# Order of three small pieces of work beside the matrix products: GLA norm signalled per bank, GLA exponentials and logs at earlier places, dilated quotient ahead of the rotary operations

## What was changed

The two semaphores' counts follow the signals: the norm of a GLA head is signalled after the second and after the fourth token block, where it was signalled once, and TensorE waits for one bank of the head before, ahead of refilling that bank. ScalarE's four exponentials of the GLA gate stand ahead of the weight split of unit 5 instead of behind it. VectorE's four logs stand ahead of the evacuation of unit 6 and follow ScalarE's logarithms one by one. In the dilated mixer VectorE's reciprocal and quotient stand ahead of the slot's early unit (its rotary operations) instead of behind it.

```diff
-        EXP_AT, LN_AT, LOG_AT = (5, 1), (6, 0), (6, 1)
+        EXP_AT, LN_AT, LOG_AT = (5, 0), (6, 0), (6, 0)
...
                         last = nc.scalar.activation(gla_normal(h)[:, b * GLA_DV:(b + 1) * GLA_DV],
                                                     banks[b // 2][:, c0:c0 + GLA_DV], ACT.Identity,
                                                     scale=sm_y[:, i], bias=shift[:, i])
-                    last.then_inc(gla_normed, 1)
+                        if b % 2:
+                            last.then_inc(gla_normed, 1)
...
-                units(True)
                 if n in DIL_ON:
                     qb = DIL_ON[n]
                     at = slice(8 * (qb % 2), 8 * (qb % 2) + DIL_H)
...
                                             ALU.mult).then_inc(dil_normed, 1)
+                units(True)
                 if n in DIL_OUT_SLOT:
...
-                pe.wait_ge(gla_normed, GLA_H)
+                pe.wait_ge(gla_normed, 2 * GLA_H)
                 pe.wait_ge(state_ready, 7 * GLA_H)
...
                     if h == 0:
                         pe.wait_ge(b_used, GLA_H)
-                    ge(pe, gla_normed, h)
+                if h:
+                    pe.wait_ge(gla_normed, 2 * (h - 1) + i + 1)
                 for b in (2 * i, 2 * i + 1):
...
-                pe.wait_ge(gla_normed, h + 1)
+                pe.wait_ge(gla_normed, 2 * (h + 1))
                 if h == 0:
```

## The computation

```python
# dilated attention (three patterns, softmax over all three together), 8 heads of 64
q, k = rotary(q), rotary(k)
p = exp(s - m);  l = sum(p);  o = (p @ v) / l

# gated linear attention (GLA), 4 heads, key width 128, value width 256, chunks of 64
log_a = log_sigmoid(a_low @ w_a2 + b_a) / 16
b = cumsum(log_a)                       # within a chunk
q_t, k_t = q * exp(b), k * exp(-b)
inner = where(causal, q_t @ k_t.T, 0) @ v
cross = q_t @ state                     # state carried from chunk to chunk
o = head_norm(inner + cross)            # (o - mean) * rsqrt(var + eps), per head and token
y = (o * silu(r)) @ w_out
```

## Baseline

| what | value |
| --- | --- |
| time, median of 3 (range) | 3294.4 us (3293.23 to 3295.99) |
| time of the profiled execution | 3294.42 us |
| span of its trace | 3292.6 us |
| TensorE matmul busy | 3229.7 us (98%) |
| TensorE in the chain that ended last | 91% |
| VectorE, ScalarE, GpSimd busy | 38%, 35%, 49% |
| mean granted TensorE clock | 0.999 |

### Profiler output for the unedited kernel

How to read it: one execution, slowest core, us unless ns; L and a number is a source line. 1 busy time by engine, 2 the same in 40 slices (tenths; PEclk the granted TensorE clock), 3 DMA queues, 4 the chain that set the end, 5 groups by cost and what they waited for, 6 DMA issues and landing times.

```text
span 3292.6 us, 42998 instructions
## 1 busy us (share of the span) xinstructions
PE 3229.7 (98%) x15492; PEld 2629.1 (80%) x15492; DVE 1244.9 (38%) x2057; ACT 1161.1 (35%) x1838; POOL 1616.0 (49%) x841
## 2 busy tenths in 40 slices
PE   8999999999999999999999999999999999999998
PEld 6668888786688887888888778888888887688887
DVE  4743124557431245411444242124311443331134
ACT  4653222456532224422333432222322333332222
POOL 5536444665364446644465245444544453354444
PEclk9999999999999999999999999999999999999999
DMA  4112222221122222322222112222222221122221
GB/s 154 52 45 103 96 98 99 84 100 52 45 103 97 98 98 84 120 98 98 96 90 85 57 64 102 96 96 96 99 96 99 98 96 65 65 90 96 99 99 64
DMA packets 82396, 293.80 MB, mean 89 GB/s; under 512 B 9035, under 2 KB 11467, under 8 KB 82028
## 3 DMA queue, kind: packets, MB, share of 16 engines
q1 hardware_dynamic: 80944, 286.06, 25.0%
q10 hardware_dynamic: 1340, 6.23, 0.5%
HBM read 290.15 MB, written 2.10 MB: 89 GB/s over the span
## 4 chain that ended last, share of the span: by engine, by line
PE 91%; POOL 3%; DVE 3%; issue 2%; ACT 1%; DMA 0%; SPq 0%; DVEq 0%; POOLq 0%; ACTq 0%
PE bank L2073 28%; PE bank L2074 28%; PE bank L2075 28%; POOL w_lo L604 1%; PE bank L2566 1%; PE bank L2546 1%; PE bank L2653 1%; POOL diag L739 1%; PE bank L2408 0%; PE bank L2688 0%; PE bank L2368 0%; PE bank L2386 0%; POOL big L674 0%; PE bank L2086 0%; PE bank L2838 0%
## 5 line engine op out<-in xcount | busy, mean ns | idle before, releaser
L604 POOL TENSOR_TENSOR w_lo<-w_raw,w_hi 128x1024 fp32r<-128x1024 f32 (+1 forms) x541 | 1308.3, 2422 | 1426.8 <-ACT w_hi L835 1379.5
L2073 PE MATMUL bank<-mvh,w_hi 128*128 128x512 f32 (+1 forms) x4464 | 1715.5, 384 | 23.2 <-DVE mvl L1361 14.7
L2075 PE MATMUL bank<-mvh,w_lo 128*128 128x512 f32 (+1 forms) x4464 | 1692.7, 379 | 0.0
L2074 PE MATMUL bank<-mvl,w_hi 128*128 128x512 f32 (+1 forms) x4464 | 1691.9, 379 | 0.0
L835 ACT ACTIVATE w_hi<-w_raw 128x1024 fp32r<-128x1024 f32 x537 | 568.3, 1060 | 1733.8 <-PE bank L2075 1720.2
L2073 PEld LDWEIGHTS bank<-mvh,w_hi 128*128 128x128 f32 x4464 | 840.1, 188 | 215.0 <-issue 44.8
L2075 PEld LDWEIGHTS bank<-mvh,w_lo 128*128 128x128 f32 x4464 | 840.0, 188 | 159.8
L2074 PEld LDWEIGHTS bank<-mvl,w_hi 128*128 128x128 f32 x4464 | 840.8, 188 | 150.4 <-issue 0.2
L1470 DVE TENSOR_TENSOR scr<-bank,rstd_b 128x512 f32<-128x512 f32 x264 | 181.4, 691 | 994.4 <-PE bank L2075 990.5
L1487 DVE TENSOR_TENSOR mvl<-big,mvh 128x512 fp32r<-128x512 f32 x132 | 270.1, 2056 | 346.6 <-ACT mvh L969 346.6
L739 POOL TENSOR_TENSOR diag<-diag,scr 128x256 f32<-128x256 f32 (+1 forms) x146 | 162.2, 1111 | 19.0 <-ACT scr L853 3.0
(11 more groups left out here) (211 smaller groups left out, 1622.8 us busy)
## 6 DMA issues: line engine op xcount, KB each, us to landing
w_raw<-in_weights SPq DMA_DIRECT2D x537, 512.0 KB, 3.2
x<-in_x SPq DMA_DIRECT2D x8, 256.0 KB, 8.5
out_y<-y SPq DMA_DIRECT2D x8, 256.0 KB, 2.2
tab<-in_dist ACTq DMA_DIRECT2D x2, 640.0 KB
tab<-in_gmlp ACTq DMA_DIRECT2D x2, 640.0 KB
tab<-in_ret_dil ACTq DMA_DIRECT2D x1, 1280.0 KB
y<-in_p ACTq DMA_DIRECT2D x2, 512.0 KB, 3.4
y<-in_rotary ACTq DMA_DIRECT2D x1, 1024.0 KB
```

The costliest lines, as they stand in the source:

```text
L604: last = nc.gpsimd.tensor_tensor(w_lo[:, slot, at], w_raw[:, slot, at], w_hi[:, slot, at].bitcast(F32), ALU.subtract)
L2073: nc.tensor.matmul(bank[:, at], hi, mvh[:, k, at], start=first, stop=False, skip_group_check=again)
L2074: nc.tensor.matmul(bank[:, at], hi, mvl[:, k, at], start=False, stop=False, skip_group_check=again)
L2075: return nc.tensor.matmul(bank[:, at], lo, mvh[:, k, at], start=False, stop=last, skip_group_check=again)
```

## Forecast, written ahead of the run

The prediction took TensorE, busy 98% of the span, to bound the kernel. Its gains 2.7 + 1.5 + 1.2 = 5.4 us (0.16%) gave 3289.2 us, range 3287.2 to 3291.4.

## On the chip

Run time stayed within half a per cent, down by 0.17%.

The changed kernel takes 3288.6 us (median of 19 runs, 3286.43 to 3290.27), the kernel before 3294.39 us beside it (19 runs). The ratio is 0.9983, with a 95% interval of 0.9977 to 0.9989: 5.8 us, 0.17%.

A forecast was written before the change was run, and what follows sets the result against it.

The forecast's parts named there:

- most likely within 0.2%: Whole kernel: chance 0.83 of a time within 0.2%, 0.15 of faster by over 0.2%, 0.02 of slower by over 0.2%.
- TensorE bounds the kernel, so only its own gaps can be won, and the gains add: Everywhere the change acts: TensorE is busy 98% of the span; three kinds of gap, 5.0 us by the waits, add.
- The norm, 2.7 us: Three GLA bank refills: release after two of four normalisations brings each about 0.9 us forward, 2.7 us for three heads.
- The gap ahead of the first GLA sums, 1.5 us: Before the GLA sums: starts lie 1.83 us apart where 0.3 us is usual, so the gap is worth 1.5 us.
- The quotient of the dilated mixer, 1.2 us: Before one refill of the dilated bank: a 1.0 us wait, worth about 1.2 us read between starts.
- The exponentials make one weight split 1.6 us late: ScalarE ahead of the split: 3.95 us of work uses 2.33 us idle; the unit fed is some 20 us away.
- The logs and the quotient delay one evacuation each: Evacuations behind the moved work: each 1 to 2 us later, with a whole unit of slack before its bank is wanted.
- Small new waits may follow: TensorE's work behind the closed gaps: it moves forward with them, perhaps with small new waits; no size given.

## Looking back

### Why the prediction was right in the time, and where its steps were off

The forecast was 3289.2 us, from 3287.2 to 3291.4, most likely within 0.2%; measured were 3288.6 us, 0.17% less.

The main cause of the 5.8 us is shown: six gaps of TensorE close or shrink, in each of which it waited for one small piece of work on ScalarE or VectorE that stood behind, or was signalled behind, other work in that engine's order. They are three refills of the GLA banks, the first GLA sums, and two refills of the dilated bank. By stages, the GLA values and turns shrink from 93.0 to 90.2 us, the stretch from the retention's last value up to the first GLA sums from 806.6 to 805.1 us, and the dilated values from 100.0 to 98.6 us: 2.8 + 1.5 + 1.4 = 5.7 us, against 5.8 us between the medians.

Point by point:

- *TensorE bounds the kernel, so only its own gaps can be won, and the gains add.* It held. With the norm's two signals alone the GLA stage took the same 90.2 us as with everything; with the quotient alone the dilated stage took 98.5 us against 98.6; with the gate's moves (exponentials and logs) alone the stretch up to the sums took the same 805.1 us. The medians of these three were 4.4, 1.6 and 1.3 us less, 7.4 us together. Their 95% intervals reach about 3 us to either side, and only that of the norm excludes no change, so the sizes rest on the stages and not on these medians.
- *The norm, 2.7 us: the refills of the GLA banks are released after two of a head's four normalisations.* The step held. The refills started 1.16 or 1.17 us behind the start of the norm instead of 2.08, and the three gaps ahead of them shrank by 0.91, 0.90 and 0.92 us, 2.73 us together.
- *The gap ahead of the first GLA sums, 1.5 us.* It fell from 1.83 to 0.23 us between starts, 1.60 us. The forecast took 0.3 us as the usual distance of two starts, where it is 0.23, and so was 0.1 us short.
- *The quotient of the dilated mixer, 1.2 us.* Here a term was missing. The forecast took the one refill of the dilated bank that the waits list, 1.16 us. The refill one block of queries earlier gained 0.14 us, which the waits can't show, since the modelled end of the last matmul reached over the gap (0.37 us between starts, 0.23 after). The stage as a whole gained 1.4 us. The last 0.1 us fits the refills themselves: the first four matmuls of the earlier one took 0.55 us where they had taken 0.63.
- *The exponentials make one weight split 1.6 us late, and its unit is some 20 us away.* It held. The split started at 2721.40 us instead of 2719.95, while the stretch itself came 0.2 us earlier, so it is late by 1.6 us as forecast. TensorE started on that weight 2740.80 - 2719.95 = 20.9 us behind the split's start before the change, and 2738.90 - 2721.40 = 17.5 us behind it after, as the split came later and the use earlier. With the logarithms put ahead of that split as well, it came 3.4 us later still beside the same products (2723.79 us, in a trace whose sums start 1.0 us earlier), GpSimd had the remainder about 10.6 us before its use, and the kernel took 3288.77 us, against 3288.6.
- *The logs and the quotient delay one evacuation each, by 1 to 2 us, inside a unit's slack.* It held. VectorE's evacuation of unit 6 came at 2726.84 us, 1.5 us later than before, and TensorE shows no wait for its bank; the one row of waits left in the GLA stretch (two waits, 1.1 us together, for the remainder of a gated head) was there before. The rotary operations behind the quotient came 1.6 and 1.2 us later beside the same products at the two refills, and TensorE has no wait in the dilated stretch.
- *Small new waits may follow.* None did: the list of TensorE's waits over the whole span has no row that was not there before.

Runs of one kernel scatter by 3 to 6 us, so the 0.6 us between forecast and median cannot be put down to one term; the missing 0.14 us and the 0.1 us of the sums go the same way. So how close the forecast came to the median is in part luck.

### What to carry to other kernels

Where one engine is busy nearly all the time, list its own waits and ask of each what the engine that it waits for did just before: here that was work with a unit of slack, and no cost of swapping the two showed. Measure a gap from start to start beside an undisturbed place, as the modelled end of a pipelined matmul hides part of a long gap and all of a short one. Signal a buffer by the part in which it is refilled; here a signal per bank instead of per head was half the gain (2.8 of 5.7 us).

### What the runs showed of the hardware

TensorE's clock can fall in unchanged code in one execution and not in another. In the changed kernel's profile it read 0.62, 0.50, 0.50 and 0.67 from 854 to 858 us, after two microseconds with 0.26 us of matmuls; with the gate's moves alone it stayed at 1.00 after 0.20 us in the same two microseconds, and in the kernel before after 0.00 us. In all six profiles TensorE stood idle for 2.24 or 2.25 us ahead of the same twelve matmuls: they took 2.16 us in those two, and 3.65 to 3.85 us in the four others. 0.50 is the lower of the two levels, 1.2 GHz of 2.4. The Trainium skill ("TensorE: Matmul & The Clock Gate", section "Part 1: The HAM clock gate (the "warmup" mystery)") says that a clock gate sets the rate by how busy TensorE has been; the traces agree in that the fall follows an idle stretch, and show that the same idle stretch does not always bring it. About 1.7 us went that way in the changed kernel's profile, more than the gate's moves (1.5 us) or the quotient's (1.4 us) gave, which is why two profiled spans don't size such a change.

The clock goes with part of the scatter of the times too: the changed kernel's runs have a median of 3289.03 us where the mean granted clock was 0.998 (13 runs) and of 3287.68 us where it was 0.999 (6 runs), and for the kernel before these are 3295.82 us (15 runs) and 3294.1 us (16 runs).

A change of ScalarE's function table cost 1.3 us here: in the changed kernel the last absolute value ends at 2716.83 + 0.60 = 2717.43 us and the first exponential starts at 2718.74. The Trainium skill ("ScalarE: Activation LUTs", section "What ACT_TABLE_LOAD costs") gives 1283 ns for the load and about 2.66 us for a switch with its drain; the load agrees with the 1.28 us of the trace, no drain shows between the two activations, and the measurement decides.
